# Memory read with tokens in the partitions: row maximum, softmax and a DMA transpose of the probabilities

## The chip, the cores and the metric

The kernel runs on all 8 cores of one Trainium2 chip. Each core takes 4 of the 32 sequences and does the same work on its own data; nothing is exchanged between cores. The time is the device time of the slowest core in microseconds (us), median of the runs.

## The reference, cut to what matters

Two decoder layers over x of shape (32, 2048, 1024). A layer projects x to 4608 columns: four parts of 1024 for the token mixer (layer 0 a gated linear recurrence, layer 1 a short convolution) and 512 query columns for the memory read, which is what changes here. Memory keys and values are the same for both layers:

```
def mem_cross_attn(zq, mem_k, mem_v):       # 4 heads of 128, 256 memory tokens
    q = zq.reshape(bsz, slen, XA_HEADS, XA_DH)
    s = einsum('bshd,bmhd->bhsm', q, mem_k).astype(float32) * (XA_DH ** -0.5)
    p = jax.nn.softmax(s, axis=-1).astype(zq.dtype)
    o = einsum('bhsm,bmhd->bshd', p, mem_v)
    return o.reshape(bsz, slen, D_XA)
```

Then y = concat(mixer output, memory read) @ w_out (1536 by 1024), and x = layer_norm(4 ** 0.25 * x + y).

## The kernel before, in words

**Tiling.** A core's 8192 tokens are 16 blocks (`sb`) of 512 tokens (`ST`). The recurrence of one block and one of 8 heads is a unit `u`, a convolution block `v`; a memory read is one layer, block and head: 2 x 16 x 4 = 128 reads. Activations lie with features in the partitions and 512 tokens along the row. An output tile is 128 tokens by 1024 features (128 tiles).

**Steps.** All engines run one loop over 146 steps (`nsteps`). Step `s` holds unit `s` (steps 0 to 127), the end of unit `s-1`, convolution `v = s-14`, one output tile and one memory read. `memory_read(s)` gives layer 1 in the steps with s mod 8 below 4, and layer 0 in the others; reads stand in steps 4 to 7, 12 to 131 and 136 to 139. The order within a step is written out by hand for each engine, and each engine takes its instructions strictly in that order, with semaphores between them.

**TensorE (PE), `tensor_program`.** In a step: two projections of the unit, scores of the last unit (L505), projection, its state (L517), the value rows (L457), the query projection of the read, half an output tile (L570), the read's scores (`read_scores`, L542), the other half tile, the unit's output (L526, L527), projection `za` of the convolution, the read's values and the sum of the exponentials (`read_values`, L551 and L555), the square sums of the unit (L534), three more projections. PSUM has 8 banks of 128x512 f32: A to D are a ring for projections and output tiles, E to H are for the named short products. The scores go to banks F and G, and the square sums reuse G after them. `open_bank` waits until the former content of a bank has been read.

**The read before.** Scores are made with memory tokens in the partitions: two products of 128x512, with the keys as weights and the queries moving. ScalarE (ACT) takes exp of each (L759) without a maximum, into E0 and E1. TensorE multiplies the values by E (bank E) and a matrix of ones by E (bank F), which gives the denominator in every partition. ACT makes its reciprocal as exp(-ln(.)) (L766, L768), and VectorE (DVE) multiplies the two (`read_out`, L1011).

**VectorE, `vector_program`.** In a step: two taps of the convolution (L1049, L1051), its gated output (L1061, after GpSimd's gate L1135), the masked scores (L929), four pairs of the state (L941, L948), the scan (L955) and what follows it, keys and queries (L978, L983), the residual of the tile (L1020 and bn_stats L1022, twice), the variance (L1024, L1026), the normalisation (L1032, L1035), `read_out` (L1011), the unit's output (L988, L996), and the product that starts the next convolution (L1043).

**GpSimd (POOL), `pool_program`.** The gate (L1135), halo copies, until step 21 the casts of weights from f32 to bf16 (L1155), and from step `CASTING` = 24 on the rstd of the tile as a power (L1115), for which L1035 waits.

**SyncE (SP), `sync_program`.** It issues nearly all DMAs in a fixed order, and a wait in that order holds up what is behind it. In a step: four weight parts of the unit, the store of a tile, the weight part of the read, from unit 24 on the transpose of the keys by DMA (L1281), four parts of the convolution, the load of the next residual rows. Weight parts live in 9 buffers, so a load waits for the projection 9 parts back. In the first 22 steps weights come as f32 through staging buffers (`stage`), are cast by GpSimd, and are written back as bf16.

Of the kernel before, what the change touches and what calls it, by code (L numbers as in the profile page):

```python
# [6 lines left out]
F32 = mybir.dt.float32  # L7
# [4 lines left out]
D = 1024  # L12
# [12 lines left out]
KEYS_BY_DMA = 24  # L25
ROWS_BY_DMA = 2
# [18 lines left out]
class Fills:  # L45
# [8 lines left out]
    def next(self, bank, name):  # L54
# [13 lines left out]
    + [f"stage{i}" for i in range(8)] + ["recast", "bounce", "wo_back0", "wo_back1"] + [f"x_first{c}" for c in range(4)]  # L68
# [4 lines left out]
       "xden", "lnst", "lnag", "lneps", "lnlog", "lnrstd", "lnc", "lnout", "xbb"]  # L73
# [3 lines left out]
class Kernel:  # L77

# [12 lines left out]
    def __init__(self, nc, es, nseq, slen):  # L91
# [23 lines left out]
        self.reads = list(self.read_no)  # L115
# [224 lines left out]
def tiles(k, es):  # L340
# [3 lines left out]
    k.tmpf = k.sb(es, "tmpf", [128, 128], F32)  # L344
# [32 lines left out]
    k.bounce = k.sb(es, "bounce", [128, D], BF16)  # L377
# [8 lines left out]
    k.rs = k.sb(es, "rs", [128, ST], F32)  # L386
# [42 lines left out]
def tensor_program(k, pe):  # L429
# [106 lines left out]
    def read_scores(l, sb, h):  # L536
        pe.wait_ge(*k.drained("xq", l, sb, h))
        sq = sb // k.nsub
        pe.wait_ge(*k.drained("kk", k.group_of(sq), h))
        for mc, b in enumerate("FG"):  # L540
            p, full = open_bank(b, "xs", l, sb, h, mc)
            T.matmul(p[:], lhsT=k.KT[:, h, sq * 256 + mc * 128:sq * 256 + (mc + 1) * 128], rhs=k.qx[:], start=True, stop=True).then_inc(full, 1)  # L542

    def read_values(l, sb, h):
        E = (k.E0, k.E1)
        p, full = open_bank("E", "xv", l, sb, h)
        sq = sb // k.nsub
# [34 lines left out]
    for s in range(k.nsteps):  # L582
# [846 lines left out]
```

## Time and profile before

| | before |
|---|---|
| median of 3 runs (lowest to highest) | 3209.99 us (3203.36 to 3211.73) |
| the profiled execution's own time | 3209.3 us |
| its span (core 3, the slowest of 3181.6 to 3208.3) | 3208.3 us |
| mean granted TensorE clock, core 3 | 0.986 |
| busy: PE, DVE, ACT, POOL | 3057.1, 2268.3, 1891.7, 551.8 us |
| q1 (DMAs issued by SP), share of 16 engines | 67.1% |

How to read it: the profile is of one execution, on its slowest core. Busy time counts instructions, not waits. "PEclk" is the clock granted to TensorE as a share of full speed. A timeline row has the start in us, the duration in us, the engine, the line, the operation with out<-in, and in brackets the idle time of that engine just before it and what ended it. Matmuls are pipelined, so one starts before the one ahead of it has ended, and the start-to-start distance is what a matmul costs.

### The profile page before, as it was taken

How to read it: one execution, taken by the hardware profiler on the slowest of the kernel's cores; microseconds unless marked ns; L12 is line 12 of the kernel's file. 1: busy time of each engine (PE TensorE's matmuls, PEld its weight loads, DVE VectorE, ACT ScalarE, POOL GpSimd, SP SyncE). 2: the span in 40 equal slices, each digit the busy share in tenths (PEclk: the TensorE clock that was granted, in tenths of full speed). 3: DMA queues.
4: the chain of work that ended last, by engine and by line, in shares of the span. 5: the costliest groups of instructions: out<-in, count | busy, mean ns of one | idle time of the engine just before them, and what ended most of it. 6: DMA issues, size and time to landing. Idle time of an engine off the chain costs nothing.

```text
span 3208.3 us, 64064 instructions; the slowest of 8 cores (3181.6 to 3208.3 us)
## 1 busy us (share of the span) xinstructions
PE 3057.1 (95%) x18880; PEld 1579.1 (49%) x18880; DVE 2268.3 (71%) x4180; ACT 1891.7 (59%) x2976; POOL 551.8 (17%) x682
## 2 busy tenths in 40 slices
PE   4669889999999999999999999999999999999997
PEld 2346444555555555555555555555555555555443
DVE  4777666777777777777777777777777777777665
ACT  3666545666656666566666666666665666666533
POOL 4433321111111111111111111111111111111121
PEclk8989999999999999999999999999999999999999
DMA  9689886876668677666867676677767667767563
GB/s 283 190 252 312 245 274 202 208 202 171 201 192 218 193 212 203 172 207 178 226 192 216 196 188 198 182 211 204 207 205 205 180 179 209 210 186 206 186 204 102
DMA packets 404943, 658.56 MB, mean 205 GB/s; under 512 B 143232, under 2 KB 159616, under 8 KB 404608
## 3 DMA queue, kind: packets, MB, share of 16 engines
q1 hardware_dynamic: 387920, 637.68, 67.1%
q0 software_dynamic: 16688, 16.78, 4.4%
q8 instruction: 165, 2.70, 0.4%
q14 instruction: 170, 1.39, 0.1%
HBM read 548.43 MB, written 94.37 MB: 200 GB/s over the span
## 4 chain that ended last, share of the span: by engine, by line
PE 84%; DVE 4%; DMA 4%; issue 3%; ACT 3%; SPq 2%; POOL 1%; DVEq 0%; ACTq 0%; POOLq 0%
PE pbB L447 12%; PE pbA L447 12%; PE pbC L447 12%; PE pbD L447 12%; PE pbC L570 5%; PE pbA L570 5%; PE pbB L570 5%; PE pbD L570 4%; DMA wo<-woutB 2%; PE pbE L551 2%; PE pbF L555 2%; PE pbD L457 2%; PE pbC L457 2%; PE pbA L457 2%; PE pbB L457 1%
## 5 line engine op out<-in xcount | busy, mean ns | idle before, releaser
L1115 POOL TENSOR_TENSOR lnmv<-lnmv,mhalf 128x1 f32<-128x1 f32 x118 | 170.6, 1446 | 1454.9 <-DVE lnmv L1026 1454.9
L447 PE MATMUL pbD<-xTb,wp 128*128 128x512 bf16 x1152 | 274.8, 382 | 3.4 <-DVE xres L1020 3.4
L447 PE MATMUL pbC<-xTb,wp 128*128 128x512 bf16 x1152 | 273.8, 381 | 0.0
L447 PE MATMUL pbB<-xTb,wp 128*128 128x512 bf16 x1152 | 273.3, 380 | 0.0
L447 PE MATMUL pbA<-xTb,wp 128*128 128x512 bf16 x1152 | 272.9, 380 | 0.0
L447 PE MATMUL pbA<-xTa,wp 128*128 128x512 bf16 x920 | 221.1, 383 | 32.1 <-DMA xTa<-xt 26.8
L1061 DVE TENSOR_TENSOR cat_late<-sgcv 128x512 bf16<-128x512 f32 x128 | 93.9, 733 | 211.7 <-POOL sgcv L1135 210.7
L447 PE MATMUL pbC<-xTa,wp 128*128 128x512 bf16 x904 | 221.1, 389 | 0.1
L1135 POOL TENSOR_TENSOR sgcv<-zab,sgcv 128x512 f32<-128x512 f32 x128 | 162.3, 1268 | 314.2 <-ACT sgcv L797 314.2
L1035 DVE SCALAR_TENSOR_TENSOR xres<-xres,lnmv,lnb 128x1024 f32<-128x1024 f32 x128 | 165.2, 1291 | 71.5 <-POOL lnmv L1115 61.8
L447 PE MATMUL pbD<-xTa,wp 128*128 128x512 bf16 x880 | 209.6, 381 | 5.9 <-DMA wp<-winB 5.9
L447 PE MATMUL pbB<-xTa,wp 128*128 128x512 bf16 x880 | 211.3, 384 | 0.0
L804 ACT ACTIVATE sgcv<-ub,convw 128x512 f32<-128x512 f32 x128 | 92.4, 722 | 192.1 <-DVE ub L1043 192.1
L734 ACT ACTIVATE sqb<-pbH 128x512 bf16<-128x512 f32 x128 | 76.5, 598 | 213.8 <-PE pbH L527 213.8
L1022 DVE BATCH_NORM_STATS2 lnst<-xres 128x6 f32<-128x512 f32 x256 | 177.6, 694 | 27.5 <-DVE xres L1020 1.4
L941 DVE TENSOR_SCALAR Ub<-W,dg 128x128 bf16<-128x128 f32 x512 | 162.5, 317 | 42.9 <-DVE W L948 2.3
L948 DVE SCALAR_TENSOR_TENSOR W<-W,dg,pbG 128x128 f32<-128x128 f32 x480 | 164.3, 342 | 38.8 <-PE pbG L517 37.4
L724 ACT ACTIVATE En<-Dt 128x512 f32<-128x512 f32 x128 | 80.6, 630 | 174.4 <-DVE Dt L961 174.4
L1049 DVE SCALAR_TENSOR_TENSOR sgcv<-ub,convw,sgcv 128x512 f32<-128x512 f32 x128 | 96.2, 751 | 119.3 <-ACT sgcv L804 119.3
L447 PEld LDWEIGHTS pbD<-xTb,wp 128*128 128x128 bf16 x1152 | 111.4, 98 | 131.2 <-issue 6.8
L447 PEld LDWEIGHTS pbC<-xTb,wp 128*128 128x128 bf16 x1152 | 111.3, 98 | 127.0 <-issue 1.7
L447 PEld LDWEIGHTS pbB<-xTb,wp 128*128 128x128 bf16 x1152 | 111.2, 98 | 126.8 <-issue 2.1
(228 smaller groups left out, 6380.0 us busy)
## 6 DMA issues: line engine op xcount, KB each, us to landing
wp<-winB SPq DMA_DIRECT2D x1044, 256.0 KB, 3.4
wo<-woutB SPq DMA_DIRECT2D x116, 768.0 KB, 8.4
xres<-x SPq DMA_DIRECT2D x128, 512.0 KB, 4.7
x<-xres SPq DMA_DIRECT2D x64, 512.0 KB, 5.0
y<-xres SPq DMA_DIRECT2D x64, 512.0 KB, 4.1
winB<-wp SPq DMA_DIRECT2D x72, 256.0 KB, 10.7
xTb<-w_in SPq DMA_DIRECT2D x35, 512.0 KB, 11.1
xTa<-xt POOLq DMA_DIRECT2D x15, 1024.0 KB, 18.8
```

The source lines that it names most:

```text
L447: mm = T.matmul(p[:], lhsT=wp[:, kc, :], rhs=xT[:, kc, :], start=(kc == 0), stop=(kc == 7))
L457: mm = T.matmul(p[:, cs], lhsT=xT[:, kc, cs], rhs=wp[:, kc, :], start=(kc == 0), stop=(kc == 7))
L570: mm = T.matmul(p[:], lhsT=rows[:, tt * 128:(tt + 1) * 128], rhs=k.wo[:, half, kc, :], start=(kc == 0), stop=(kc == 11))
L804: A.activation(out=k.cv[:], in_=k.ub[:, 2:ST + 2], func=AF.Copy, scale=k.convw[:, 2, c:c + 1]).then_inc(S["cv0"], 1)
L941: V.tensor_scalar(out=k.Ub[:, cs], in0=W[:], scalar1=dg[:, 4 + c:5 + c], scalar2=None, op0=ALU.mult).then_inc(S["ub"], 1)
L948: V.scalar_tensor_tensor(out=W[:], in0=W[:], scalar=dg[:, 4 + c:5 + c], in1=ds[:, cs], op0=ALU.mult, op1=ALU.add).then_inc(S["state"] if c ...
L1022: V.bn_stats(out=st[:, half, :], in_=xr[:, hs]).then_inc(S["lnst"], 1)
L1035: V.scalar_tensor_tensor(out=xr[:], in0=xr[:], scalar=mv[:, 2:3], in1=k.lnb[l][:], op0=ALU.mult, op1=ALU.add).then_inc(S["lnout"], 1)
L1049: V.scalar_tensor_tensor(out=k.cv[:], in0=k.ub[:, 1:ST + 1], scalar=k.convw[:, 1, c:c + 1], in1=k.cv[:], op0=ALU.mult, op1=ALU.add).then_i ...
L1061: V.tensor_tensor(out=k.cat("c", v), in0=k.sg[:], in1=k.cv[:], op=ALU.mult).then_inc(S["conv"], 1)
L1115: P.tensor_tensor(out=mv[:, 2:3], in0=mv[:, 1:2], in1=k.mhalf[:], op=ALU.pow).then_inc(S["lnrstd"], 1)
L1135: P.tensor_tensor(out=k.sg[:], in0=k.zaf[:], in1=k.sg[:], op=ALU.mult).then_inc(S["mgate"], 1)
```

## The change

The read is turned round. The scores are made with the queries as weights, so that 128 tokens lie in the partitions and 256 memory tokens along the row: four products of 256 columns instead of two of 512. DVE takes the negated row maximum, ACT takes exp with that as its bias and sums the row in the same instruction, DVE makes the reciprocal of the four sums, and the probabilities P are E times the reciprocal, in bf16. For the reads before step 24 (`PROBS_BY_DMA`; 16 reads) DVE does this product, TensorE transposes P (8 transposes of 128x128) and DVE copies the result out of PSUM. For the other 112 reads GpSimd does the product (`probs`), and SP transposes P by DMA. The product with the values moves to the next step (`read_values` of the read of s-1), its result is copied by ACT (`read_out`), and the product with ones goes. To make room, E, P and PT share space found elsewhere: the weight staging loses one buffer, the bounce buffer of layer 1's output weights becomes two halves of it, and `rs` is the same tile as `En`.

```
 # tensor_program
 def read_scores(l, sb, h):
     for half, b in enumerate("FG"):
         p, full = open_bank(b, "xs", l, sb, h, half)
+        for i in range(2):
+            tt = 2 * half + i
+            mm = T.matmul(p[:, i * 256:(i + 1) * 256], lhsT=k.qx[:, tt * 128:(tt + 1) * 128], rhs=k.KT[:, h, sq * 256:(sq + 1) * 256], start=True, stop=True)
-        T.matmul(p[:], lhsT=k.KT[:, h, ...], rhs=k.qx[:], start=True, stop=True).then_inc(full, 1)
+def read_transposes(l, sb, h):          # reads before step 24
+    pe.wait_ge(S["xp"], k.read_no[l, sb, h] + 1)
+    for b in range(8):
+        mm = T.transpose(out=pb[:, b, :], in_=k.P[:, b // 2, b % 2 * 128:(b % 2 + 1) * 128], identity=k.ident[:])
 def read_values(l, sb, h):
+    if n < k.by_pe_count:
+        pe.wait_ge(*k.drained("pt", l, sb, h))
+    else:
+        pe.wait_ge(S["xpt"], 16 * (n - k.by_pe_count + 1))
     for mc in range(2):
+        mm = T.matmul(p[:].rearrange("p (a t) -> p a t", a=4), lhsT=k.VV[:, 2 * sq + mc, h * 128:(h + 1) * 128], rhs=k.PT[:, :, mc, :], start=(mc == 0), stop=(mc == 1))
-    p, full = open_bank("F", "xd", l, sb, h)
-    for mc in range(2):
-        mm = T.matmul(p[:], lhsT=k.ones[:], rhs=E[mc][:], start=(mc == 0), stop=(mc == 1))
 # in the step
+    if k.memory_read(s - 1):
+        read_values(*k.memory_read(s - 1))
-    if read and s >= SHORT_STEPS:
-        read_values(*read)
 # scalar_program
 def read_exp(l, sb, h):
+    act.wait_ge(S["xmax"], 2 * n + 2)
+    act.wait_ge(S["xrec"], n)
+    act.wait_ge(S["xp"], n)
+    for tt in range(4):
+        op = A.activation(out=k.E[:, tt, :], in_=k.psum(*name)[:, tt % 2 * 256:(tt % 2 + 1) * 256], func=AF.Exp, bias=k.nmx[:, tt:tt + 1], accum_out=k.den[:, tt:tt + 1])
-def read_den(l, sb, h):                 # ln and exp of 128x512
+def read_out(l, sb, h):                 # was DVE's
+    A.copy(out=k.cat(kind, n), in_=k.psum("xv", l, sb, h)[:]).then_inc(k.drain("xv", l, sb, h), 1)
 # vector_program, in the step
         unit_keys(u)
+    if read:
+        read_max(*read)
     if tile:
         residual(*tile)
+    if read:
+        read_reciprocal(*read)
+    if read and s < PROBS_BY_DMA:
+        read_probs(*read)
+    if tile:
         normalise(*tile)
-    if read:
-        read_out(*read)
+def read_max(l, sb, h):
+    for half in range(2):
+        V.tensor_reduce(out=k.nmx[:, 2 * half:2 * half + 2], in_=k.psum(*name)[:].rearrange("p (t m) -> p t m", t=2), axis=mybir.AxisListType.X, op=ALU.max, negate=True).then_inc(S["xmax"], 1)
+def read_reciprocal(l, sb, h):
+    dve.wait_ge(*k.drained("xs", l, sb, h, 1))
+    V.reciprocal(out=k.rden[:], in_=k.den[:]).then_inc(S["xrec"], 1)
+def read_columns(l, sb, h):             # reads before step 24
+    V.tensor_copy(k.PT[:].rearrange("p a b t -> p (a b t)"), k.psum("pt", l, sb, h)[:].bitcast(BF16)).then_inc(k.drain("pt", l, sb, h), 1)
 # pool_program, in the step, between rstd and halo_out
+    if k.memory_read(s) and s >= PROBS_BY_DMA:
+        probs(*k.memory_read(s))
+def probs(l, sb, h):
+    pool.wait_ge(S["xrec"], n + 1)
+    P.tensor_tensor(out=k.P[:], in0=k.E[:], in1=k.rden[:].unsqueeze(2).to_broadcast([128, 4, 256]), op=ALU.mult).then_inc(S["xp"], 1)
 # sync_program, in the step, after the second convolution part
+def transpose_probs(l, sb, h):
+    sp.wait_ge(S["xp"], n + 1)
+    sp.wait_ge(*k.full("xv", *k.heads_list[n - 1]))
+    Y.dma_start_transpose(out=k.PT[:].rearrange("p a b t -> p (a b) t"), in_=k.P[:].rearrange("p a m -> p (a m)")).then_inc(S["xpt"], 16)
 # staging buffers of the casts
             elif f < late:
-                t = (0, 1, 5, 6, 7)[f % 5]
+                t = (0, 5, 6, 7)[f % 4]
             else:
-                t = (0, 1, 7)[f % 3]
+                t = (0, 7)[f % 2]
```

## Rows read from the trace of the kernel before

**Rows 1.** Section 1 of the page: busy us, share, instructions of each engine.
```profile
PE 3057.1 (95%) x18880; PEld 1579.1 (49%) x18880; DVE 2268.3 (71%) x4180; ACT 1891.7 (59%) x2976; POOL 551.8 (17%) x682
```
**Rows 2.** Windows, a steady stretch: us of stretch, busy us by engine, PEclk, DMA share, GB/s.
```profile
1474.00:1496.00 22.00, 22.00 (x140) 11.44 (x138) 16.20 (x32) 13.38 (x22) 2.85 (x3) 1.00 0.48 154
```
**Rows 3.** The page's chain of work that ended last, by engine.
```profile
PE 84%; DVE 4%; DMA 4%; issue 3%; ACT 3%; SPq 2%; POOL 1%; DVEq 0%; ACTq 0%; POOLq 0%
```
**Rows 4.** PE timeline, two steps following each other, and the removed product.
```profile
1500.26 0.39 PE L505 MATMUL pbF<-qtb,ktb 128*128 128x128 bf16 x4
...
1514.17 0.59 PE L555 MATMUL pbF<-E,ones 128*128 128x512 bf16 x2
1514.60 0.38 PE L534 MATMUL pbG<-sqb,ones 128*128 128x512 bf16 x1
...
1523.45 0.39 PE L505 MATMUL pbF<-qtb,ktb 128*128 128x128 bf16 x4
```
**Rows 5.** DVE timeline over one step, from L1061 to L1061: what waits, what changes.
```profile
1500.85 0.69 DVE L1061 TENSOR_TENSOR cat_late<-sgcv 128x512 bf16<-128x512 f32 x1 [1.71 <-POOL sgcv L1135]
...
1502.71 0.35 DVE L948 SCALAR_TENSOR_TENSOR W<-W,dg,pbG 128x128 f32<-128x128 f32 x1 [0.38 <-PE pbG L517]
...
1505.37 1.23 DVE L955 TENSOR_TENSOR_SCAN lf<-ones,lf 128x512 f32<-128x512 bf16 x1 [0.29 <-ACT lf L712]
...
1511.84 0.69 DVE L1020 SCALAR_TENSOR_TENSOR xres<-xres,pbC 128x512 f32<-128x512 f32 x1 [0.34 <-PE pbC L570]
...
1513.82 1.27 DVE L1032 SCALAR_TENSOR_TENSOR xres<-xres,lnmv,lng 128x1024 f32<-128x1024 f32 x1
...
1515.61 1.28 DVE L1035 SCALAR_TENSOR_TENSOR xres<-xres,lnmv,lnb 128x1024 f32<-128x1024 f32 x1 [0.52 <-POOL lnmv L1115]
...
1516.81 0.68 DVE L1011 TENSOR_TENSOR cat_late<-pbE,rden 128x512 bf16<-128x512 f32 x1
...
1519.11 0.68 DVE L1043 TENSOR_TENSOR ub<-pbB,zab 128x512 f32<-128x512 f32 x1
...
1524.03 0.69 DVE L1061 TENSOR_TENSOR cat_late<-sgcv 128x512 bf16<-128x512 f32 x1 [1.71 <-POOL sgcv L1135]
```
**Rows 6.** POOL timeline of a step: the gate and the power.
```profile
1499.48 1.26 POOL L1135 TENSOR_TENSOR sgcv<-zab,sgcv 128x512 f32<-128x512 f32 x1 [2.49 <-ACT sgcv L797]
...
1514.04 1.45 POOL L1115 TENSOR_TENSOR lnmv<-lnmv,mhalf 128x1 f32<-128x1 f32 x1 [13.17 <-DVE lnmv L1026]
```
**Rows 7.** Timeline of POOL and DVE where instructions of both overlap, or do not.
```profile
277.86 1.04 POOL L1155 CAST wp<-lnb 128x1024 bf16<-128x1024 f32 x1 [6.79 <-DMA lnb<-w_in]
277.93 2.05 DVE L1035 SCALAR_TENSOR_TENSOR xres<-xres,lnmv,lnb 128x1024 f32<-128x1024 f32 x1 [3.32 <-ACT lnmv L669]
...
329.69 1.03 POOL L1155 CAST bounce<-lng 128x1024 bf16<-128x1024 f32 x1
329.87 1.39 DVE L1061 TENSOR_TENSOR cat_late<-sgcv 128x512 bf16<-128x512 f32 x1 [1.79 <-POOL sgcv L1135]
...
653.62 0.55 POOL L1115 TENSOR_TENSOR lnmv<-lnmv,mhalf 128x1 f32<-128x1 f32 x1 [12.87 <-DVE lnmv L1026]
```
**Rows 8.** Instruction groups by form: busy us, mean ns, idle before. Prices for added instructions.
```profile
L917 DVE COPY xTb<-pbE 128x1024 bf16<-128x1024 bf16 x8 | 5.5, 682 | 0.0
L759 ACT ACTIVATE E<-pbF 128x512 bf16<-128x512 f32 x128 | 74.2, 580 | 3.0 <-PE pbF L542 2.8
L728 ACT ACTIVATE dg<-dg 128x4 f32<-128x4 f32 x128 | 24.1, 189 | 0.0
```
**Rows 9.** DMA transposes: a key transpose's window (1509.46 to 1513.9), and row transposes.
```profile
q1 hardware_dynamic: 544, 0.13, 15.0%
...
xTb<-xbb SPq DMA_TRANSPOSE x56, 5.2
```
**Rows 10.** PE timeline of the slowest step of the cast phase.
```profile
489.59 0.39 PE L505 MATMUL pbF<-qtb,ktb 128*128 128x128 bf16 x4
522.63 0.39 PE L505 MATMUL pbF<-qtb,ktb 128*128 128x128 bf16 x4
```

More of the change, by code:

```diff
@@ L67 @@
     + ["mem_in0", "mem_in1", "mstat", "mvar", "mlog", "mrstd", "mneg", "mnorm", "mscale", "mtb", "ktok", "xtb0", "xtb1"]
-    + [f"stage{i}" for i in range(8)] + ["recast", "bounce", "wo_back0", "wo_back1"] + [f"x_first{c}" for c in range(4)]
+    + [f"stage{i}" for i in range(8)] + ["recast", "bounce0", "bounce1", "wo_back0", "wo_back1"] + [f"x_first{c}" for c in range(4)]
     + [f"{n}{i}" for n in ("part", "back") for i in range(NPARTS)] + [f"wo_load{i}" for i in range(4)]
@@ L114, in __init__ @@
         self.tiles = list(self.tile_no)
-        self.reads = list(self.read_no)
+        self.heads_list = list(self.read_no)
         self.part_list = list(self.part_no)
@@ L376, in tiles @@
     k.stg = k.sb(es, "stg", [128, D], F32)
-    k.bounce = k.sb(es, "bounce", [128, D], BF16)
+    k.bounce = [k.lnb[1][:, i * 512:(i + 1) * 512].bitcast(BF16) for i in range(2)]
     k.stage = [k.lng[1][:], k.lnb[1][:]] + [t[:] for t in k.xres]
@@ L609, in tensor_program @@
             project_rows((0, u, 2), xT)
+        if k.memory_read(s - 1) and s <= PROBS_BY_DMA:
+            read_transposes(*k.memory_read(s - 1))
         if s == 0:
@@ L845, in scalar_program @@
             conv_a(v)
-        if read:
-            read_den(*read)
+        if k.memory_read(s - 1):
+            read_out(*k.memory_read(s - 1))
         if k.has_unit(u - 1):
@@ L1075, in vector_program @@
             feature_major(*k.rows_by_pe(s))
+        if k.memory_read(s - 1) and s <= PROBS_BY_DMA:
+            read_columns(*k.memory_read(s - 1))
         if k.has_unit(u):
@@ L1083, in vector_program @@
             memory_affine(k.memory_rows(s, 1))
+        if read:
+            read_max(*read)
         if tile:
             residual(*tile)
+        if read:
[3 more added lines that the diff above has]
+        if tile:
             normalise(*tile)
-        if read:
-            read_out(*read)
         if k.has_unit(u - 1):
@@ L1144, in cast @@
         elif part[:2] == ("o", 1):
-            out = k.bounce[:]
-            pool.wait_ge(S["bounce"], 16 * part[2])
+            out = k.bounce[part[2] % 2]
+            if k.stage_last[1] < f:
+                pool.wait_ge(S["recast"], k.stage_last[1] + 1)
+            pool.wait_ge(S[f"bounce{part[2] % 2}"], 16 * (part[2] // 2))
         else:
@@ L1218, in write_back @@
                 sp.wait_ge(S["recast"], f + 1)
-                Y.dma_start(out=weights_bf16(k, part), in_=k.bounce[:]).then_inc(S["bounce"], 16)
+                Y.dma_start(out=weights_bf16(k, part), in_=k.bounce[part[2] % 2]).then_inc(S[f"bounce{part[2] % 2}"], 16)
             elif part[0] != "o" and k.goes_back(part):
@@ L1244, in load_out @@
         sp.wait_ge(S[f"wo_back{half}"], 32)
-        sp.wait_ge(S["bounce"], 16 * 12)
+        for i in range(2):
+            sp.wait_ge(S[f"bounce{i}"], 16 * 6)
         for g in range(2):
@@ L1334, in sync_program @@
             transpose_keys(s - 1)
-        for part in loads[:-1]:
+        for part in loads[:min(2, max(0, len(loads) - 1))]:
+            load_part(part)
+        if s > PROBS_BY_DMA and k.memory_read(s - 1):
+            transpose_probs(*k.memory_read(s - 1))
+        for part in loads[2:max(2, len(loads) - 1)]:
             load_part(part)
@@ L1353, in sync_program @@
             sp.wait_ge(S["recast"], len(k.cast_list))
+            for i in range(2):
+                sp.wait_ge(S[f"bounce{i}"], 16 * 6)
             load_norm(1)
```

108 lines of the change are left out of this document (63 added, 45 removed).

## The prediction

> **What bounds the kernel now.** I read the page's busy times first: TensorE has 95% of the span, VectorE 71% [rows 1]. The windows say where the other 5% are: in the steady part (steps 24 to 127) TensorE is busy 22.00 of 22.00 us at full granted clock while VectorE is busy 16.20 [rows 2]. The chain of waits runs over TensorE for 84% of the span [rows 3]. So I went to the timeline. Two neighbouring steps are 1523.45 - 1500.26 = 23.19 us apart on TensorE [rows 4], without a gap. 104 such steps make 2412 us. VectorE takes the same 23.18 us from L1061 to L1061 [rows 5], and the reader should look at its waits there. Three of them are for work of others that would be long done if VectorE came later: 0.38 (TensorE's state product), 0.29 (the logarithm), 0.34 (the half tile), together 1.01 us. The others (1.71 for the gate, 0.52 for the power, those on its own last result) answer something VectorE itself did just before, so they move with it. VectorE is a serial loop of 23.18 - 1.01 = 22.17 us per step, though its busy share is 71%. It has 1 us of room, not 7.
>
> **What the change takes from TensorE.** The product with ones goes: start to start it costs 14.60 - 14.17 = 0.43 us [rows 4]. Four score products of 256 columns move as many columns as two of 512, and I cost them at nothing more; at worst each shows its weight load, some 0.1 us. The period by TensorE becomes 22.76 us. Moving the value product to the next step costs TensorE nothing.
>
> **ScalarE** loses two passes of 512 (ln and exp), gains the copy of the output and makes four exps of 256 instead of two of 512. A pass of 512 is 0.58 us and one of 4 elements 0.19 [rows 8], so one of 256 is about 0.39. That is -1.2 + 0.6 + 0.4 = -0.2 us a step; a separate read-out of each row sum would make it up to +0.4. ScalarE is idle 8 us of 22 [rows 2], which covers both.
>
> **VectorE.** Two row maxima come in between the keys and the residual. Each reads 512 f32 from PSUM; the nearest row, L1020, takes 0.69 [rows 5], of which the next instruction overlaps 0.08: 2 x 0.61 = 1.22 us (bounds 0.8, if a one-input pass is lighter, and 1.5). The reciprocal of four numbers adds 0.06, `read_out` goes with 0.68. Without any meeting of engines the loop is 22.17 + 1.22 + 0.06 - 0.68 = 22.77 us: exactly TensorE's new 22.76. The room is used up, and everything more that VectorE waits for is paid in full.
>
> **GpSimd's product, and what is behind it.** E times the reciprocal is 1024 f32 with both inputs in SBUF. The gate, the same instruction over 512, takes 1.26 us [rows 6]; less a fixed part, for which I take the 0.19 of ScalarE's smallest pass [rows 8], and doubled this is 2.35 us. The bounds are 1.04, a cast of 1024 with one input [rows 7], and 2.6, twice the gate with a little for the broadcast. It is released by the reciprocal, which stands directly ahead of VectorE's two normalisation passes L1032 and L1035, and it follows the power on GpSimd. Queued behind it are only a halo copy and the next step's gate, and the gate waits 2.49 us anyway [rows 6].
>
> But both normalisation passes read two SBUF tiles. The rows show what then happens: L1061, 0.69 us alone, took 1.39 when a GpSimd cast had begun 0.18 before it, and L1035, 1.28 alone, took 2.05 behind a cast [rows 5, 7]. In each case the end is the end of the cast plus the full own time (329.69 + 1.03, less a little, + 0.69 = 331.3). The other way round, the power takes 0.55 when it comes ahead of L1032 [rows 7] and 1.45 when it comes 0.22 behind [rows 6]: it ends 0.40 after L1032 does. So today GpSimd waits for VectorE. After the change the order at this place is L1032, power, product, L1035: GpSimd goes from the power to the product at once, while L1035 has to wait for the power's semaphore. L1035 then begins 0.40 + 2.35 = 2.75 us after L1032's end instead of 0.52: **+2.23 us per step, serially**. If the product comes ahead of L1032 instead, L1032 pays about the same. The loop is 22.77 + 2.23 = 25.0 us.
>
> What the rows show blocking a VectorE pass is a one-input cast; taken alone they would give a hold of 1.04 us. The Trainium skill, page "SBUF — State Buffer", section "Who interferes with whom", says that a VectorE instruction with two SBUF inputs and a GpSimd one that reads SBUF exclude each other for the whole instruction, that who begins first holds the port, and that a VectorE pass with one SBUF input is not touched. By the casts alone the loop would be 23.7 us and the time about 3280; by the rule the whole product counts and it is the sum below. The trace agrees with the rule as far as it goes (1.39 for 0.69). The page "GPSIMD Engine Reference" (Elementwise — side-by-side cycle accounting) has 4497 ns for an add of 2048 f32, from which my estimate for 1024 is 2.25 us; by it the time would be 3405.
>
> **What this does further on.** The maximum comes late, so ScalarE's exps, the squares behind them and then TensorE's square sums (L534, which reuse bank G) come late: TensorE will wait there some 2 us per step. That is where the lost time shows, not what causes it: TensorE has 25.0 - 22.76 = 2.2 us to give. VectorE's product that starts the convolution (L1043, at 19.11 in this step) falls further back against TensorE, and the gate with it; both are in the loop already.
>
> **DMA.** A key transpose takes 15.0% of the 4.44 us window [rows 9], 0.67 us of all 16 engines; one of P is twice as large, 1.33 us, and 112 of them add 4 to 5 points to the queue's 67%. From issue to landing the transposes of this size take 5.2 us [rows 9]. Against L505 of its step, L1032 begins 13.6 us in [rows 4, 5]; VectorE will fall back by some 4 us before TensorE waits for it, so the product ends at about 13.6 + 4 + 1.3 + 2.8 = 21.7. The value product of the next step begins 0.4 before L555's place, 13.5 after L505, so at 38.5. Of these 17 us the transpose takes 5.2: about 11 are spare. SP waits for the product and holds two convolution parts and the residual rows; parts are loaded one step ahead, so that is covered unless it grows to some 15 us.
>
> **Before step 24.** There VectorE makes the product itself (about 1.2 us) and copies the transposed P (0.68 [rows 8]); TensorE's 8 transposes cost what the product with ones did. Its loop is 22.77 + 1.9 = 24.6 us. Steps 12 to 17, 22 and 23 are about as long as the steady ones: + some 1.3 us each, about +10 in all. The staging has one buffer fewer: in the slowest step (522.63 - 489.59 = 33.0 us [rows 10]) five casts share three buffers, then two; one more turnaround of about 4 us in steps 20 and 21: +8. Bounds for both together: 0 and 45. After step 131 TensorE gains 0.43 in some steps and VectorE may lose 2 in others: taken as zero, bounds -5 and +12.
>
> **Sum.** 104 x (25.0 - 23.19) = 188; + 18; against the profiled execution's 3209.3 (span 3208.3, median of the runs 3210.0, so no correction): **3415 us**, 6.4% slower.
>
> **Rivals.** (1) *The product does not hold VectorE up*, as the two meet differently or the port is shared out: then TensorE stays the bound, 104 x -0.43 = -45, +18: 3183 us, 0.8% faster. It decides from the point where L1035 begins under 0.5 us after L1032. For it speaks that no row has this very pair; against it the three pairs of rows 7. (2) *Balance*: a hold of under 0.5 us, which loses what TensorE gives (22.77 + 0.42 = 23.19) and with the early steps and lighter maxima ends at 3200 to 3220. It needs a product over four times faster than the gate. (3) *The transposes are late*: SP stands behind P, weights or P^T land more than 11 us late in steps that also move rows and output weights; each us beyond costs one on top of 25.0. With 1 us this is 3415 + 104 = 3520. The 67% queue speaks for it, the 11 us against.
>
> **Chances.** Forecast 0.83, (1) 0.09, (2) 0.04, (3) 0.04. Within the forecast: product at 1.04 us gives a loop of 23.7 and 3280, at 2.6 with maxima of 1.5 a loop of 25.5 and 3470; I put little on the first, as the gate is the same operation. The range is 3285 to 3475; it leaves out (1), (2) and (3), 0.17. A difference of 0.3% is about what a measurement can tell here. Faster 0.10, same 0.04, slower 0.86.
>
> **What would show it.** L1035 waiting 2.7 us on GpSimd or lasting 3.6 instead of 1.28; L534 of TensorE waiting for the squares about 2 us a step; VectorE's waits of 0.38, 0.29 and 0.34 gone; a period of 25.0 between L505 rows; transposes landing well ahead of L551. Wrong if L1032 and L1035 keep 1.28 and the period is 22.8, or if TensorE waits for a DMA.

## The result, and the profile after

| | before | changed |
|---|---|---|
| median in the compared runs | 3210.86 us | 3388.11 us |
| span of the profiled execution, slowest core | 3208.3 us | 3387.7 us |
| busy: PE, DVE, ACT, POOL | 3057.1, 2268.3, 1891.7, 551.8 us | 3050.5, 2515.6, 1896.2, 776.3 us |
| q1, share of 16 engines | 67.1% | 68.9% |

The change makes the kernel 5.6% slower: the ratio is 1.0558, with the interval 1.0533 to 1.0582. The forecast was 6.4%. Ratios below are to the kernel before, measured beside each kernel. The ratios are of undisturbed executions alone; the times are medians of all executions, but in e1 and e5, where half or more were disturbed, of the undisturbed ones.

First the page of the changed kernel: the span, busy time by engine (us, share, instructions), the DMA queue, the chain that ended last by engine, and three groups (busy us, mean ns | idle before and what ended it).

```profile
span 3387.7 us, 65976 instructions; the slowest of 8 cores (3368.2 to 3387.7 us)
PE 3050.5 (90%) x19008; PEld 1595.3 (47%) x19008; DVE 2515.6 (74%) x4468; ACT 1896.2 (56%) x3616; POOL 776.3 (23%) x794
...
q1 hardware_dynamic: 506192, 667.06, 68.9%
...
DVE 35%; issue 26%; ACT 10%; PE 10%; POOL 10%; DMA 5%; DVEq 2%; SPq 2%; ACTq 0%; POOLq 0%
...
L1170 POOL TENSOR_TENSOR lnmv<-lnmv,mhalf 128x1 f32<-128x1 f32 x118 | 187.4, 1588 | 1460.1 <-DVE lnmv L1074 1460.1
L1083 DVE SCALAR_TENSOR_TENSOR xres<-xres,lnmv,lnb 128x1024 f32<-128x1024 f32 x128 | 333.7, 2607 | 65.0 <-POOL lnmv L1170 60.5
...
L1179 POOL TENSOR_TENSOR P<-E,rden 128x1024 bf16<-128x1024 f32 x112 | 213.6, 1907 | 11.4 <-DVE rden L1044 11.4
```

TensorE's share of the chain has gone from 84% [rows 3] to 10%, and VectorE leads it. The second normalisation pass, L1035 before and L1083 now, has a mean of 2607 ns. In [rows 5] it took 1.28. The wait in front of it has not grown: 60.5 us in 118 is 0.51 each, as the 0.52 of [rows 5]. So the cost is in the *length* of a VectorE instruction and counts as VectorE being busy. This is why its share rose to 74% although the engine does little more: of its 247 us more of busy time, 169 are this row's (333.7 - 128 x 1.285).

A window of the changed kernel (stretch, its us, busy us of PE, PEld, DVE, ACT, POOL, PEclk, DMA share, GB/s):

```profile
1474.00:1496.00 22.00, 20.69 (x134) 10.82 (x132) 16.84 (x30) 12.52 (x25) 3.58 (x5) 1.00 0.77 180
```

Against [rows 2] TensorE, at the same full clock, is busy 20.7 of 22.0 us and no longer all of them. Now one step of the changed kernel, from its timeline (start, duration, engine, line, operation; in brackets the idle time before):

```profile
1601.68 0.39 PE L511 MATMUL pbF<-qtb,ktb 128*128 128x128 bf16 x4
...
1613.06 0.69 DVE L1038 TENSOR_REDUCE nmx<-pbF 128x2 f32<-128x512 f32 x1
1613.66 0.68 DVE L1038 TENSOR_REDUCE nmx<-pbG 128x2 f32<-128x512 f32 x1
1614.55 0.47 ACT L783 ACTIVATE E<-pbF,nmx 128x256 f32<-128x256 f32 x1 [2.16 <-DVE nmx L1038]
1614.92 0.19 ACT L783 ACTIVATION_READ_ACCUMULATOR E<-pbF,nmx 128x1 f32 x1
...
1617.11 0.38 PE L540 MATMUL pbG<-sqb,ones 128*128 128x512 bf16 x1 [1.35 <-ACT sqb L754]
1617.71 0.18 DVE L1044 RECIPROCAL rden<-den 128x4 f32<-128x4 f32 x1
1617.81 1.25 DVE L1080 SCALAR_TENSOR_TENSOR xres<-xres,lnmv,lng 128x1024 f32<-128x1024 f32 x1
1617.84 1.63 POOL L1170 TENSOR_TENSOR lnmv<-lnmv,mhalf 128x1 f32<-128x1 f32 x1 [13.31 <-DVE lnmv L1074]
1619.44 1.89 POOL L1179 TENSOR_TENSOR P<-E,rden 128x1024 bf16<-128x1024 f32 x1
1619.58 2.83 DVE L1083 SCALAR_TENSOR_TENSOR xres<-xres,lnmv,lnb 128x1024 f32<-128x1024 f32 x1 [0.52 <-POOL lnmv L1170]
1621.46 1.22 SPq L1358 DMA_TRANSPOSE PT<-P  x1
...
1625.95 0.39 PE L511 MATMUL pbF<-qtb,ktb 128*128 128x128 bf16 x4
```

Read it from the reciprocal down. The power L1170 runs beside L1080 and ends 0.41 after it. GpSimd goes on to the product L1179 at once. L1083 starts 0.14 later, and ends 1.08 after the product: 1619.44 + 1.89 + 1.28 = 1622.61 against the 1622.41 shown, so it is as if it had begun when the product ended. On TensorE the mark L511 comes 24.27 us after the last one (L505 in [rows 4]: 23.19), and most of the 1.5 us by which this is over TensorE's own 22.76 is the hole of 1.35 before the square sums.

**Where the 179 us lie.** The mark L505, now L511, splits the span at step 24 and step 128. Before: 569.89 and 2981.12, changed: 635.59 and 3141.91. So:

| part | before | changed | difference | predicted |
|---|---|---|---|---|
| up to step 24 | 569.9 | 635.6 | +66 | +18 (0 to 45) |
| 104 steps | 2411.2 (23.18 each) | 2506.3 (24.10 each) | +95 | +188 (25.0 each) |
| tail | 227.2 | 245.8 | +19 | 0 (-5 to 12) |

The total is near the forecast because a steady part half as costly as predicted met two ends that were mis-sized the other way. That the errors nearly cancel is luck: the measured steady part with the predicted ends would have been 3209 + 95 + 18 = 3322 us, 3.5% slower.

A mark is of the slowest core. Within one kernel the eight cores' marks of step 24 lie up to 21 us apart (549.2 to 570.6 before, 620.2 to 635.6 changed), while their 104 steps differ by 4 us at most. The medians of the cores differ by 65 us at step 24 and by 18 in the tail, as the table has it.

### The profile page after: what moved, and what is told of

Read it like the earlier page. It is cut to its first block, busy times and chain, and to the rows that moved or that the text cites. A ratio compares the mean times of both kernels' runs of the same rounds, so it can differ in the third digit from the quotient of the medians.

```text
span 3387.7 us, 65976 instructions; the slowest of 8 cores (3368.2 to 3387.7 us)
## 1 busy us (share of the span) xinstructions
PE 3050.5 (90%) x19008; PEld 1595.3 (47%) x19008; DVE 2515.6 (74%) x4468; ACT 1896.2 (56%) x3616; POOL 776.3 (23%) x794
## 3 DMA queue, kind: packets, MB, share of 16 engines
q1 hardware_dynamic: 506192, 667.06, 68.9%
## 4 chain that ended last, share of the span: by engine, by line
DVE 35%; issue 26%; ACT 10%; PE 10%; POOL 10%; DMA 5%; DVEq 2%; SPq 2%; ACTq 0%; POOLq 0%
POOL lnmv L1170 5%; DVE xres L1068 4%; DVE nmx L1038 4%; DVE lf L983 4%; POOL sgcv L1199 4%; DVE W L976 3%; DVE Ub L969 3%; DMA xres<-x 3%; DVE lnst L1070 3%; ACT L825 2%; DVE Dt L989 2%; DVE En L1016 2%; DVE ub L1091 2%; ACT En L744 2%; DVE Ab L957 2%
## 5 line engine op out<-in xcount | busy, mean ns | idle before, releaser
L1170 POOL TENSOR_TENSOR lnmv<-lnmv,mhalf 128x1 f32<-128x1 f32 x118 | 187.4, 1588 | 1460.1 <-DVE lnmv L1074 1460.1
L1083 DVE SCALAR_TENSOR_TENSOR xres<-xres,lnmv,lnb 128x1024 f32<-128x1024 f32 x128 | 333.7, 2607 | 65.0 <-POOL lnmv L1170 60.5
L783 ACT ACTIVATE E<-pbF,nmx 128x256 f32<-128x256 f32 x256 | 118.8, 469 | 272.9 <-DVE nmx L1038 272.8
L1179 POOL TENSOR_TENSOR P<-E,rden 128x1024 bf16<-128x1024 f32 x112 | 213.6, 1907 | 11.4 <-DVE rden L1044 11.4
L540 PE MATMUL pbG<-sqb,ones 128*128 128x512 bf16 x128 | 49.0, 383 | 152.4 <-ACT sqb L754 152.2
L1097 DVE SCALAR_TENSOR_TENSOR sgcv<-ub,convw,sgcv 128x512 f32<-128x512 f32 x128 | 96.2, 752 | 119.6 <-ACT sgcv L832 119.6
```

The costliest lines, as they stand in the source:

```text
L783: op = A.activation(out=k.E[:, tt, :], in_=k.psum(*name)[:, tt % 2 * 256:(tt % 2 + 1) * 256], func=AF.Exp, bias=k.nmx[:, tt:tt + 1], accum ...
L1083: V.scalar_tensor_tensor(out=xr[:], in0=xr[:], scalar=mv[:, 2:3], in1=k.lnb[l][:], op0=ALU.mult, op1=ALU.add).then_inc(S["lnout"], 1)
L1170: P.tensor_tensor(out=mv[:, 2:3], in0=mv[:, 1:2], in1=k.mhalf[:], op=ALU.pow).then_inc(S["lnrstd"], 1)
L1179: P.tensor_tensor(out=k.P[:], in0=k.E[:], in1=k.rden[:].unsqueeze(2).to_broadcast([128, 4, 256]), op=ALU.mult).then_inc(S["xp"], 1)
```

## The experiments

Theory A, the prediction's own: GpSimd's product holds L1083 up. Its rivals are that something else in the new read makes the steps long, or the wait that the product puts in SP's queue.

**e1: the same wait and place, without reading.** The product becomes a write of a constant, so the normalised probabilities are left out.

```
-        P.tensor_tensor(out=k.P[:], in0=k.E[:], in1=k.rden[:].unsqueeze(2).to_broadcast([128, 4, 256]), op=ALU.mult).then_inc(S["xp"], 1)
+        P.memset(k.P[:], 0.0625).then_inc(S["xp"], 1)
```

> GpSimd's product of E and the reciprocal (L1179) is replaced by a memset of P: same place, same waits, same releases, nothing read from SBUF. The normalised probabilities are left out of the computation by this. Everything else of the change stays, the maxima and the late exps on VectorE and ScalarE too. Theory A (the product holds up L1083 because both read SBUF, and this is what makes VectorE's loop longer than TensorE's): L1083 falls from 2.61 us on average to 1.28, the steady period from 24.27 us to 22.8, and the time to about 3388 - 104 x 1.5 = 3232 us. Rival B (the loop is long because of the two maxima, the reciprocal, and ScalarE's four exps with their read-outs, and the overlap with GpSimd only coincides): the period stays at 24.0 to 24.3 and the time at 3360 to 3390 us. If GpSimd's mere presence counted and not its reading, L1083 would still last over 2 us.

Measured: 1.013 (1.0106 to 1.0155), 3245.85 us. Groups of e1, and then its timeline:

```profile
L1083 DVE SCALAR_TENSOR_TENSOR xres<-xres,lnmv,lnb 128x1024 f32<-128x1024 f32 x128 | 164.9, 1288 | 64.2 <-POOL lnmv L1170 61.0 <-DVE xres L1080 1.8 <-ACT lnmv L686 1.4
L1179 POOL MEMSET P<- 128x1024 bf16 x112 | 105.9, 945 | 11.4 <-DVE rden L1044 11.4
```

```profile
1615.39 0.94 POOL L1179 MEMSET P<- 128x1024 bf16 x1
1615.54 1.29 DVE L1083 SCALAR_TENSOR_TENSOR xres<-xres,lnmv,lnb 128x1024 f32<-128x1024 f32 x1 [0.52 <-POOL lnmv L1170]
...
2946.90 0.39 PE L511 MATMUL pbF<-qtb,ktb 128*128 128x128 bf16 x4
2969.66 0.39 PE L511 MATMUL pbF<-qtb,ktb 128*128 128x128 bf16 x4
```

The write begins at the very place of the product and lies beside L1083 for 0.8 us, and L1083 keeps its 1.29. The period is TensorE's own, 22.76 us; the 104 steps average 22.85. With the hold gone TensorE is the bound again. (The write is also shorter than the product, 0.94 against 1.89 us, and P is ready a microsecond sooner for SP. But an exclusion that counted mere presence would have lengthened L1083 by those 0.8 us, and the time lost in the changed kernel stands in L1083's own row, which is the row that fell.) The steps fell by 1.25 us each on average (24.10 to 22.85) where 1.5 was expected, and the tail by 14; 3232 us was expected. What is left of e1's time above the kernel before is the start (step 24 at 634.84, unchanged).

**e2: the product away from the passes.** The reciprocal, and with it the product, moves behind the convolution's first product on VectorE.

```
-        if read:
-            read_reciprocal(*read)
...
             unit_out(u - 1)
+        if read and s >= PROBS_BY_DMA:
+            read_reciprocal(*read)
```

> One instruction moves: for the reads from step 24 on, VectorE makes the reciprocal after the unit's output (L1016, L1024) instead of ahead of the normalisation. GpSimd's product then starts when VectorE has only instructions ahead of it that read PSUM or wait for ScalarE (L1024 if it comes after, the convolution's product L1091, the wait of 0.92 for the tap). Theory A: the 1.9 us product fits beside the 0.7 us product from PSUM and the 0.9 us wait, and meets at most the first tap; L1083 lasts 1.28 us, the period is 22.8 to 23.2 us, the time 3388 - 104 x (24.27 - 23.0) = 3256 us, between 3230 and 3280. Rival B (VectorE and ScalarE have too much work as such): nothing is saved, 3370 to 3400 us. Rival C (the transposes are near their limit, as P is now 3 us later): TensorE waits for PT at L572 in most steps and the time stays above 3330 us.

Measured: 1.0292 (1.0268 to 1.0316), 3297.72 us, 42 over what I expected and outside the 3230 to 3280. Timeline of e2, the product in its new place and a later stretch of SP:

```profile
1606.31 0.17 DVE L1044 RECIPROCAL rden<-den 128x4 f32<-128x4 f32 x1
1606.47 0.69 DVE L1091 TENSOR_TENSOR ub<-pbA,zab 128x512 f32<-128x512 f32 x1
1606.62 1.89 POOL L1180 TENSOR_TENSOR P<-E,rden 128x1024 bf16<-128x1024 f32 x1 [3.15 <-DVE rden L1044]
1608.09 0.98 DVE L1097 SCALAR_TENSOR_TENSOR sgcv<-ub,convw,sgcv 128x512 f32<-128x512 f32 x1 [0.92 <-ACT sgcv L832]
...
1648.63 2.69 SPq L1303 DMA_DIRECT2D wp<-winB  x2
1656.09 1.24 SPq L1359 DMA_TRANSPOSE PT<-P  x1
1657.42 1.02 SPq L1303 DMA_DIRECT2D wp<-winB  x2
```

TensorE's waits in e2 from 700 to 2900 us (wait and what ended it: us in all, times, longest):

```profile
PE pbA L587 <- DMA wo<-woutB: 18.4, 14, 2.4
PE pbG L523 <- DMA ktok<-ktb: 12.0, 9, 2.9
```

What SP waited for P in the same stretch (in the changed kernel it was 154.6 us in 92 steps):

```profile
SPq L42 <- POOL P L1180: 421.9, 94, 5.9
```

The hold has nearly gone: the product now meets the first tap L1097, which reads two SBUF tiles and takes 1.09 us on average instead of 0.75. L1091, which begins 0.15 before the product and reads bank A in PSUM beside `zab`, keeps its 0.69. Most steps are 22.76 us. But every eighth (26, 34 and so on to 114; twelve in all) takes 24.6 to 27.6, and these hold nearly all the waits for output weights. SP issues nothing from 1651.32 to 1656.09, in front of the transpose, which goes out as soon as the product ends, and the loads of the steps ahead stand behind it. The stretch shown is of a step that still took 22.76 us; in the steps that need most loads TensorE waits for output weights and key transposes. P is ready 21.0 us after the mark (1606.62 + 1.89 - 1587.47) against 19.65 in the changed kernel; against the next mark, as the steps are shorter, it is 2.9 us later: 1.7 us ahead of it and not 4.6. TensorE does not wait for P^T, as rival C had it.

**e10: e2 with the transpose of P last in SP's step**, behind the loads that no longer have to stand behind P.

```
-        if s > PROBS_BY_DMA and k.memory_read(s - 1):
-            transpose_probs(*k.memory_read(s - 1))
...
             load_rows(*tile)
+        if s > PROBS_BY_DMA and k.memory_read(s - 1):
+            transpose_probs(*k.memory_read(s - 1))
```

> The run with the late reciprocal (3298 us), with one thing more: the transpose of P is the last DMA of SP's step. ScalarE's copy of the memory columns stays where the change has it. The run that had both came to 3221 us, 77 us less than the late reciprocal alone, where 18 + 32 were expected. If the columns give their 18 us here too, this run must give 3221 + 18 = 3239 us; if the order in SP's queue alone gives all 77, 3221 us.

Measured: 1.0101 (1.008 to 1.0123), 3236.78 us. The same waits in e10, and a step of SP in its timeline:

```profile
PE pbA L587 <- DMA wo<-woutB: 2.0, 3, 0.7
PE pbG L523 <- DMA ktok<-ktb: 1.7, 2, 1.5
```

```profile
1605.88 6.14 SPq L1303 DMA_DIRECT2D wp<-winB  x4
1612.11 0.38 SPq L1335 DMA_DIRECT2D xres<-x  x1
1613.32 1.22 SPq L1359 DMA_TRANSPOSE PT<-P  x1
```

One moved line is worth 61 us, 1.91 points of ratio: the steps go from 23.19 to 22.82 us (39 us) and the tail from 247.6 to 229.7. The waits that went are 27 of the 30 us of e2's rows, and SP's waits for P fell from 421.9 us to 54.5. The transposes are as many as in e2, so it was their place in the order and not the load on the DMA engines. The expectation was met (3239).

**e3: the product on VectorE in every step**, so that it holds up nobody and VectorE pays it openly. GpSimd's `probs` goes.

```
-        if read and s < PROBS_BY_DMA:
+        if read:
             read_probs(*read)
```

> VectorE makes the product for all reads, right behind the reciprocal, as it does before step 24; GpSimd makes none. Theory A: the pass of 1024 costs VectorE about 1.25 us in its loop and L1083 is free of its 1.55 us hold, so the period is 24.27 - 1.55 + 1.25 = 24.0 us and the time about 3360 us: slightly less than with GpSimd, which means that GpSimd's help is worth nothing. If GpSimd's product cost VectorE nothing (rival B), the period would rise to 25.5 us and the time to about 3510 us.

Measured: 1.0374 (1.0358 to 1.039), 3323.72 us. Group of e3, and its product in the timeline:

```profile
L1172 POOL TENSOR_TENSOR lnmv<-lnmv,mhalf 128x1 f32<-128x1 f32 x118 | 72.1, 611 | 1452.3 <-DVE lnmv L1076 1452.3
```

```profile
1621.61 0.18 DVE L1044 RECIPROCAL rden<-den 128x4 f32<-128x4 f32 x1
1621.89 1.23 DVE L1053 TENSOR_TENSOR P<-E,rden 128x1024 bf16<-128x1024 f32 x1
1623.04 1.28 DVE L1082 SCALAR_TENSOR_TENSOR xres<-xres,lnmv,lng 128x1024 f32<-128x1024 f32 x1
1624.50 1.28 DVE L1085 SCALAR_TENSOR_TENSOR xres<-xres,lnmv,lnb 128x1024 f32<-128x1024 f32 x1 [0.18 <-DVE xres L1082]
```

VectorE makes the product in 1.23 us, and the kernel is 1.8 points faster than with GpSimd's help (1.0374 against 1.0558). The average step is 23.61 us, 0.49 less than the 24.10 of the changed kernel. The rows have the whole of it. From the reciprocal to the first pass it is 1.43 us instead of 0.10 (1617.71 to 1617.81), so the product costs 1.33. The hold of 1.51 is gone. And the second pass no longer waits 0.52 us for the power but about 0.2 for the first pass, which is another 0.31: 1.51 + 0.31 - 1.33 = 0.49. The power has a mean of 0.61 us, 1.59 in the changed kernel: behind VectorE's product the first pass comes later, and the power is done by then, as in the last of [rows 7]. The expectation of 3360 us left this wait out, and the tail, which is 232.2 us instead of 245.8. VectorE's loop without the product, with the wait for the power, is 23.61 - 1.33 + 0.31 = 22.59 us.

**e4: ScalarE's copies of the memory columns ahead of the exps**, in the steps that still prepare the memory.

```
-        if read:
-            read_exp(*read)
         if k.memory_rows(s, 2):
             memory_columns(k.memory_rows(s, 2))
+        if read:
+            read_exp(*read)
```

> Only the early steps are touched: ScalarE copies the transposed memory rows out of bank E (L695) ahead of the read's exps instead of behind them. In the changed kernel TensorE waits 27.2 us in four steps at the value product (L572) for this copy, because the exps ahead of it wait for VectorE's maximum. Theory: steps 5 to 8, which are 36 us longer than before, lose 20 to 30 us of it, and the time is about 3388 - 25 = 3363 us. Rival (the early steps are longer because of VectorE's own extra work and the weight casts, and the wait at L572 only moves): the time stays within 8 us of 3388.

Measured: 1.0521 (1.0499 to 1.0544), 3370.08 us. The waits of TensorE in the changed kernel, over the whole span and, the last row, from 342 to 452 us (from the mark of step 14 to that of step 18; the expectation of e9 calls them 15 to 18):

```profile
PE pbG L540 <- ACT sqb L754: 152.2, 110, 6.3
PE pbE L572 <- ACT cat_late L695: 27.2, 4, 8.3
PE pbE L572 <- DMA PT<-P: 2.1, 1, 2.1
...
PE pbG L540 <- ACT sqb L754: 17.1, 3, 6.3
```

and in e4:

```profile
PE pbE L572 <- ACT cat_late L695: 10.4, 4, 5.0
```

The 27.2 us are four steps in which ScalarE's copy of bank E stood behind exps that waited for VectorE's maxima. Of these 17 went, and step 24 comes 19.4 us earlier (616.18). The ratio fell by 0.37 points, 12 us, which its interval of 0.25 does not tell from 19. (In e4's profiled execution the tail was 255.6 us, 10 longer than in the changed kernel's, with TensorE's granted clock at 0.83 there and not 0.92.)

A part of these early us is TensorE's clock. Windows of steps 4 to 7, before and changed:

```profile
96.46:184.52 88.06, 57.09 (x436) 32.93 (x437) 62.86 (x108) 56.33 (x93) 30.66 (x26) 0.93 0.61 176
92.99:210.94 117.95, 70.63 (x461) 40.71 (x459) 67.33 (x123) 56.15 (x110) 31.20 (x31) 0.77 0.55 161
```

TensorE now waits more there (47.3 us idle instead of 31.0), its mean granted clock is 0.77 instead of 0.93, and its busy time is longer by 13.5 of the 30 us. In e4 the same steps take 96.6 us, at a clock of 0.88.

**e6: the staging of the weights as before** (E in bf16 and a bounce tile of its own give the third and fifth buffer back).

```
-                t = (0, 5, 6, 7)[f % 4]
+                t = (0, 1, 5, 6, 7)[f % 5]
-                t = (0, 7)[f % 2]
+                t = (0, 1, 7)[f % 3]
```

> The change as it is, but with the weight staging of the kernel before (five buffers, then three) and a bounce buffer of its own; the room comes from keeping E in bf16. Theory: the missing staging buffer costs the 15 us by which steps 20 to 22 grew (36, 37 and 35 us instead of 29, 31 and 33); they fall back to within 2 us each, and the time is about 3388 - 12 = 3376 us. Rival: those steps grew by VectorE's product and copy and the longer chain through the exps; the time stays within 4 us of 3388. E in bf16 halves what GpSimd reads: if its product gets shorter than 1.9 us, the steady period falls below 24.2 as well, by as much.

Measured: 1.0521 (1.0497 to 1.0545), 3375.14 us. Steps 19 to 21, from mark to mark (the expectation calls them 20 to 22), shrink from 36.0, 37.4 and 35.0 us to 30.3, 32.8 and 31.7, and step 22 comes 11.4 us earlier. The group of the product in e6:

```profile
L1180 POOL TENSOR_TENSOR P<-E,rden 128x1024 bf16<-128x1024 bf16 x112 | 213.1, 1903 | 11.4 <-DVE rden L1045 11.4
```

Half the bytes to read and the same 1.90 us.

**e5 and e7: the edits together.** e5 is e10 with the columns first, e7 is e5 with e6's staging. Their diffs are those above.

> On top of the late reciprocal: SP issues the transpose of P as the last thing of its step (behind the residual rows) instead of between the convolution's weight parts, and ScalarE copies the memory columns ahead of the exps as in the run before. With the late reciprocal the steady period was 22.8 us in five or six of eight steps but 24.6 to 26.2 in one of eight, with 18.4 us of waits for wo<-woutB and 12.0 us for ktok<-ktb on TensorE between 700 and 2900 us. Theory: P is ready 3 us later, SP stands waiting for it, and what is behind it in its queue (the second half of wo, the next key transpose) comes late; moved behind them, the long steps fall to under 23.3 us and the time is 3298 - 18 (columns) - 32 = about 3248 us. Rival: the long steps come from the DMA engines themselves, loaded by the added transposes when rows and wo move too; then they stay and the time is 3275 to 3285 us.

> Everything of the change is kept, with the four mendings together: late reciprocal, transpose of P last in SP's step, memory columns first, staging as before with E in bf16. If the costs found singly add up: 3248 - 12 = about 3236 us, 1.0% slower than the kernel before; what is left are the early steps 5 to 19, where the chain from the maximum over exps, squares and square sums makes each step longer. If they don't add up (one hides another) 3245 to 3260.

Measured: e5 1.0053 (1.0027 to 1.008), 3225.92 us; e7 1.0016 (0.9992 to 1.004), 3217.75 us. Both are some 20 us under what was expected, which had put the order in SP's queue at 32 us. The edits add. In points of the ratio e2 gave 2.66, e10 1.91 more, e4 and e6 0.37 each: 5.31 in all, and e7 is 5.42 under the changed kernel. The steps after 24 are faster than before by then (step 128 less step 24 is 2388.6 against 2411.2), and step 24 is still 32 us late (601.73 against 569.89).

**e9: e7 with the early reads' reciprocal and product behind `unit_out`**, to see if VectorE's own product is what makes the steps before 24 long.

```
-        if read and s < PROBS_BY_DMA:
-            read_reciprocal(*read)
-            read_probs(*read)
...
-        if read and s >= PROBS_BY_DMA:
+        if read:
             read_reciprocal(*read)
+        if read and s < PROBS_BY_DMA:
+            read_probs(*read)
```

> On top of the mended whole change (1.0016 of the kernel before): before step 24 too, VectorE makes the reciprocal and the product after the unit's output instead of ahead of the normalisation. In the early steps that have no output tile (15 to 18, 27 to 28 us instead of 23.4 to 25) VectorE waits 2.2 us for the exps at the reciprocal, then makes the product for 1.2 us, and only then the unit's output, for which the next convolution waits. Theory: that wait and the product stand in the chain there; moved behind the unit's output, steps 15 to 18 and some neighbours lose 1 to 1.5 us each and the time falls by 6 to 12 us, to 0.997 to 1.000 of the kernel before. Rival: the chain runs through the exps, the squares and the square sums, which come later than before either way, as the unit's output waits for them as well; then less than 3 us change.

Measured: 1.0042 (1.0027 to 1.0058), 3218.99 us: nothing gained. Steps 14 to 17 take 112.5 us instead of e7's 109.8, and step 24 comes at 611.46 instead of 601.73. TensorE's wait for the squares in steps 14 to 17 is still there, in e9:

```profile
PE pbG L541 <- ACT sqb L755: 16.7, 3, 5.9
```

It was 18.8 in e7 and 17.1 in the changed kernel. So it does not come from the product. It points to the chain ahead of it, maximum, exps, squares, square sums: in these four steps the exps wait 9.4 us for the maxima in the changed kernel and 8.9 in e9.

**e8 and e11: the first 16 reads in the old form, the rest in the new one.** Both are the same kernel: e5's orders, the old staging, and the read of before up to step 23.

```
+        if read and SHORT_STEPS <= s < PROBS_BY_DMA:
+            old_values(*read)
-        if k.memory_read(s - 1):
+        if k.memory_read(s - 1) and s > PROBS_BY_DMA:
             read_values(*k.memory_read(s - 1))
```

> Hybrid: the 16 reads before step 24 are made as in the kernel before (no row maximum, product with ones, no transposes on TensorE), with its staging; the 112 from step 24 on as in the change, with the late reciprocal and the transpose of P last in SP's step. Theory: the early steps take what they took before, the steady ones 22.8 instead of 23.2 us: 3210 - 104 x 0.4 = 3165 us, and with some long steps left 3165 to 3190, 0.7 to 1.4% faster than the kernel before. Rival: the tail or the hand-over at step 24 costs what the steady part gains; 3195 to 3215.

> The hybrid once more (the read of before in the first 16 reads, the change with its two re-orderings in the other 112), with more rounds, since its interval was wide: 0.9823 to 0.9974. From the steady period of 22.76 us instead of 23.19 I expect 0.987 to 0.990 of the kernel before, 3165 to 3175 us.

Measured: 0.9898 (0.9823 to 0.9974), 3168.8 us, and again 0.9871 (0.9853 to 0.9889), 3162.95 us. It is faster than both kernels, by 1.3% against the kernel before. Busy line of e11's page, a window, and two marks of its timeline:

```profile
PE 3014.1 (95%) x18880; PEld 1580.6 (50%) x18880; DVE 2348.4 (74%) x4404; ACT 1919.8 (61%) x3536; POOL 809.8 (26%) x794
```

```profile
1474.00:1496.00 22.00, 22.00 (x141) 11.58 (x140) 16.54 (x34) 14.09 (x27) 5.35 (x5) 1.00 0.58 161
```

```profile
1614.51 0.39 PE L513 MATMUL pbF<-qtb,ktb 128*128 128x128 bf16 x4
1637.27 0.39 PE L513 MATMUL pbF<-qtb,ktb 128*128 128x128 bf16 x4
```

TensorE is busy 22.00 of 22.00 us as in [rows 2], now with a period of 22.76. Its 43 us less of busy time are about the 112 products with ones (112 x 0.43 = 48). Step 24 comes at 566.18, 35.5 us ahead of e7 (46 by the medians of the cores): that is what the new read costs before step 24 with the orders of e7. The 104 steps average 22.75.

## Why the prediction was right and wrong

**The place and the kind of the loss: right.** e1 shows it by taking the reading away and leaving everything else but the length. L1083 lasts longer, with the wait before it unchanged; TensorE waits at the square sums (152.2 us in 110 steps, 1.4 each, where 2 were predicted); VectorE's waits of 0.38, 0.29 and 0.34 [rows 5] were absorbed. TensorE's new period is 22.76, as worked out. The transposes are in time: from issue to landing their median is 3.2 us (5.2 was taken), and TensorE waits for P^T once, 2.1 us.

**"L1035 then begins 0.40 + 2.35 = 2.75 us after L1032's end ... +2.23 us per step": the mechanism held, the term was mis-sized.** By the prediction's own formula a product of 1.91 us gives 0.40 + 1.91 - 0.52 = 1.79, so 0.44 of the error is the product's price. The step that gave 2.35 was to take a fixed part of 0.19 from the gate's 1.26 and double it; the two sizes, 1.26 for 512 and 1.91 for 1024, would by a straight line have a fixed part of 0.61. Most of the other 0.28 is the "full own time": L1083 ends 0.20 before the product's end plus 1.28, the "less a little" of [rows 7] that the sum then left out. Leaving out the 16 instances without a product (1.28 each), the other 112 have (333.7 - 16 x 1.288) / 112 = 2.80 us, a hold of 1.51. The estimate of 2.25 us, from the Trainium skill, "GPSIMD Engine Reference", "Elementwise — side-by-side cycle accounting", was above the measured 1.91 too. The exclusion that the Trainium skill, "SBUF — State Buffer", "Who interferes with whom", states is what the rows show, 2.80 against 1.28 beside a product that reads and 1.29 beside a write that does not (e1).

**"Without any meeting of engines the loop is 22.77": a little high.** The maxima cost what was said (0.60 each, start to start), but e3 gives 22.59 for VectorE's loop without the product, and the changed kernel 24.10 - 1.51 = 22.59 as well. The period is thus 22.6 + 1.5 = 24.1 and not 25.0. Of the 93 us that the steady part fell short of, 75 are the hold's (0.72 x 104) and 18 the loop's.

**"Before step 24 ... +18 (0 to 45)": wrong, +66.** The prediction costed steps 12 to 17, 22 and 23 and the staging, and put steps 4 to 11 at nothing, where over half of the loss lies. From mark to mark, in us:

| steps | before | changed | e7 | e11 |
|---|---|---|---|---|
| 4 to 11 | 162.4 | 201.1 | 180.2 | 161.1 |
| 14 to 17 | 95.8 | 110.6 | 109.8 | 94.4 |
| 19 to 21 | 93.5 | 108.4 | 92.2 | 93.8 |

There are three parts.
- *Staging, 8 predicted:* 11 (e6). Right.
- *Not seen:* the bank E of the value product is drained by ScalarE in the steps that prepare the memory, and those copies stand behind exps that now wait for VectorE. 19 us by e4. I costed ScalarE by its busy time, "idle 8 us of 22, which covers both", and not by what stands behind a wait that is new in its queue. Nor had I a term for the clock, which fell to 0.77 in steps 4 to 7.
- *"VectorE's product and copy", 10 predicted:* the early reads cost 35.5 (e7 to e11). e9 shows that the place of the product is not it. That the squares are late because exps wait for maxima is argued from the 17 us of waits, and not tried alone. They lie in steps 14 to 17, where e7 is 15 us over e11. The 19 us of steps 4 to 11 stay open.

**"After step 131 ... zero (-5 to 12)": wrong, +19.** With a write in place of the product (e1) the tail is 231.6 us, 4 over before, and with the product on VectorE (e3) 232.2; with the product late (e2) it is 247.6 and with SP's order mended as well (e10) 229.7. The read does not lengthen the tail by itself. The hold and SP's wait for P are what is left: the runs don't part them, since in e1 and e3 P is also ready sooner.

**"SP waits for the product and holds two convolution parts and the residual rows ... covered unless it grows to some 15 us": wrong as a rule.** e2 had P ready 1.4 us later and steps of 23.19 us where 22.76 was TensorE's own, and e10's order gave 61 us back. In the changed kernel's steady part little of this showed (7.5 us of waits for wo<-woutB in six steps, against 18.4 in e2): its steps are 1.3 us longer than e10's, and VectorE set them.

**Rivals.** (1) was excluded by L1083's length. (2) did not occur: the hold was 1.51 and not under 0.5. (3), late transposes, did not occur: it was right to give it little, though its neighbour, late weights behind the transpose, is what e2 met.

## What to carry to other kernels

Work given to GpSimd is not free beside a VectorE instruction that reads two SBUF tiles (L1083, 1.28 to 2.83 us). Here it was free beside one that reads PSUM and one SBUF tile (L1091 in e2). Where no such place is to be had, keep it on VectorE when its time there (1.33 us) is less than the hold it causes (1.51). When an instruction gets a new wait, list what stands behind it on its own engine *and in the DMA order*, for each kind of step and not for the steady one alone: here moving one DMA to the end of its step gave 61 us. And a new form of an operation need not be taken in every phase: the old read where VectorE has no room and the new one where TensorE is the bound is 1.3% faster than the kernel before, while the new read in all steps, with every order mended, is no faster.

## What I had not expected of the hardware

- The hold is seen as a longer instruction and not as a wait: L1083 lasts 2.83 us with 0.52 of idle time before it. A search for waits on GpSimd finds only the 0.52 for the power that was there before.
- GpSimd's 1024-element product takes 1.91 us from f32 and 1.90 from bf16 (e6), a 1024-element write 0.945 (e1), and the latter doesn't hold VectorE.
- An exp with a row sum is two records: 0.47 us and a read-out of 0.19, so four exps of 256 show as eight rows.
- The power over 128x1 shows 1.59 us on average and 0.61 when it doesn't meet L1080 (e3); most of its length in the changed kernel's trace is VectorE's pass.
